# Modulation spread through the projections, and output product, second norm and router logits in one stage by tiles

### What does this kernel compute?

```python
for layer in range(DEPTH):
    need_ctx = layer < DEPTH - 1
    mod = jnp.split(jax.nn.silu(c) @ ada_w[layer] + ada_b[layer], 6, axis=-1)   # 1024 x 6144, for c and for c_ctx
    hl = _rms(x, norm1_g[layer]) * (1.0 + sc1) + sh1
    hc = _rms(ctx, norm1_g[layer]) * (1.0 + csc1) + csh1
    y_ctx, y_lat = _token_mixers(hc, hl, ...)          # begins with h @ w_in + b_in, ends with y @ w_out
    x = x + g1 * y_lat
    x = x + g2 * _expert_choice_ffn(_rms(x, norm2_g[layer]) * (1.0 + sc2) + sh2, ...)
    # the same for ctx where need_ctx

def _expert_choice_ffn(h, router_w, w_gate, w_up, w_down):
    cap = 2 * n // 16                                  # 128 latent, 32 context tokens for each expert
    aff = jax.nn.softmax(h @ router_w, axis=-1)
    gate, idx = lax.top_k(jnp.swapaxes(aff, 1, 2), cap)
    ...
```

### What was edited?

The 24 modulation panels are cut in two parts. The first 2048 columns of layer 0 (four panels, 8 MB) come first, loaded by rows. The other 20 panels, eight of layer 0 and all twelve of layer 1, are worked out inside the projections of layer 0, one after about every twentieth of their work: eight matmuls with a stationary operand of 32 columns (30 of them zero), four side by side at column positions 0, 32, 64 and 96 of the array, and one more matmul that adds the four strips. Norm 1 and the projections become one stage, in which the first groups' transposes and products alternate, and in layer 1 the first weight panels and the biases are loaded before the stage before has ended. Output product, norm 2 and logits become one stage: each tile is multiplied, added, squared, scaled, transposed and multiplied by the router weights (already scaled by the modulation) while the next tile's product runs; the first expert's gate weights are loaded there too. The top-k works on two halves of 512 latent tokens in 32 rows (the context's in 16 more), and the two sorted lists of 128 are then merged by comparing one with the other reversed. Nothing changes in the recurrences, the attention and the experts but where weights lie.

```diff
+        FRONT = [(0, 2), (2, 4), (6, 4)]
+        FM_SEQ = [2, 3, 0, 1, 4, 5, 6, 7, 8, 9]
+        MODS = [(0, n) for n in range(4, 12)] + [(1, n) for n in range(12)]
+        FIRST = [(0, 2), (2, 2), (4, 2), (6, 1), (7, 1)]
...
+            head = int(upto[5])
+            at_mod = [int(np.searchsorted(upto, head + (c + 0.3) * (upto[-1] - head) / (len(MODS) + 0.6))) for c in range(len(MODS))] if l == 0 else []
+            after = {m: c for c, m in enumerate(at_mod)}
...
+            def load_mod(e, c):
+                ml, n = MODS[c]
+                w = a["ada_w"][ml].rearrange("(k p) n -> p k n", p=P)
+                if c:
+                    e.wait_ge(S("ada_mm"), 4 + c)
+                else:
+                    e.wait_ge(S("norm_ss"), g0 + 3)
+                    e.wait_ge(S("ada_row"), 4)
+                for h in range(2):
+                    e.dma_start(halves[h], w[:, 4 * h:4 * h + 4, n * 512:(n + 1) * 512]).then_inc(S(f"ada_w{h}"), 16)
+                if c:
+                    e.wait_ge(S("ada_row"), 4 + c)
+                if c == early:
+                    e.wait_ge(S("fm_mm"), fb + len(fm))
+                e.dma_start(aux(c)[2][0:2, :], a["ada_b"][ml, n * 512:(n + 1) * 512].partition_broadcast(2)).then_inc(S("ada_b"), 16)
+
+            def store_mod(e, c):
+                ml, n = MODS[c]
+                e.wait_ge(S("ada_row"), 4 + c + 1)
+                e.dma_start(modd[2 * ml:2 * ml + 2, n * 512:(n + 1) * 512], aux(c)[1][0:2, :]).then_inc(S("mod_out"), 16)
+
+            def before(e):
+
+                biases(e)
+                for q in range(2):
+                    load_f(e, q)
+
...
+                    for i, (k, n) in enumerate(FIRST):
+                        e.dma_start(first[:, k:k + n, :], w[:, k:k + n, 0:2048]).then_inc(S(f"ada_w{i}"), 16)
+                        if i == 2:
+                            load_x(e, 0)
+                        if i == 1:
...
+                def partial(m):
+
+                    if m in after:
+                        c = after[m]
+                        if c:
+                            e.wait_ge(S("ada_row"), 4 + c)
+                        for h in range(2):
+                            e.wait_ge(S(f"ada_w{h}"), 16 * (c + 2))
+                            for k in range(4):
+                                mm = e.matmul(ps[32 * k:32 * k + 32, 7, :], cT[:, 4 * h + k, :], halves[h][:, k, :], start=h == 0, stop=h == 1,
+                                              skip_group_check=True, tile_position=(0, 32 * k))
+                        mm.then_inc(S("ada_mm"), 1)
+                    if m - 1 in after:
+                        c = after[m - 1]
+                        e.wait_ge(S("ada_cp"), c + 1)
+                        e.matmul(ps[0:2, 7, :], K("pick"), aux(c)[0], start=True, stop=True).then_inc(S("ada_sum"), 1)
+
+                if l == 0:
+                    e.wait_ge(S("c_silu"), 2)
+                    for i, (k0, nk) in enumerate(FIRST):
+                        e.wait_ge(S(f"ada_w{i}"), 16)
+                        for k in range(k0, k0 + nk):
+                            for n in range(4):
+                                mm = e.matmul(ps[0:2, n, :], cT[:, k, 0:2], first[:, k, 512 * n:512 * n + 512], start=k == 0, stop=k == KD - 1)
+                                if k == KD - 1:
+                                    mm.then_inc(S("ada_mm"), 1)
+                    turn(0, range(4))
+                    e.wait_ge(S("ada_row"), 4)
+                    for m in range(16):
+                        mm = e.transpose(ps[:, 0, 2 * m:2 * m + 2], row0[0:2, m * P:(m + 1) * P], ident[0:2, 0:2])
+                    mm.then_inc(S("ada_t"), 1)
+                    e.wait_ge(S("ada_t"), 2)
+                    turn(0, range(4, KD))
+                else:
+                    turn(0, range(KD))
+                if l == 0:
+                    feature(0)
+                turn(1, range(KD))
+                for m in range(1 - l, 3 - l):
+                    feature(m)
+                turn(2, range(KD))
+                for m in range(3 - l, len(fm)):
+                    feature(m)
+                    partial(m)
+                for m, (n, j, c0, c1) in enumerate(tm):
+                    if m == 0:
...
+            shift = V(46464, (2 * NE,))
             jo = 0 if l == 0 else JC
             nout = NJ - jo
             ob = (0, NJ)[l]
...
-                    if m == 0:
-                        e.wait_ge(S("wo_in"), 48 * (l + 1))
                     if m >= 2:
                         e.wait_ge(S("wo_p"), ob + m - 1)
                     for n in range(2):
+                        if m == 0:
+                            e.wait_ge(S(f"wo_in{n}"), 16 * (l + 1))
                         for k in range(KD):
                             y = yt[m % 2][:, k, :] if k < 4 else TM[:, j, 256 + P * (k - 4):256 + P * (k - 3)]
                             mm = e.matmul(ps[:, 2 + 2 * (m % 2) + n, :], y, wo[:, k, n * 512:(n + 1) * 512], start=k == 0, stop=k == KD - 1)
                     mm.then_inc(S("wo_mm"), 1)
-                for m, j in enumerate(range(jo, NJ)):
+
...
+                def turn_n(m):
+                    e.wait_ge(S("xn_done"), nb + ob + m + 1)
+                    if m:
+                        for b in range(2):
+                            e.wait_ge(S(f"norm_h{b}"), hb + ob + m)
+                    for k in range(KD):
+                        mm = e.transpose(ps[:, 6 + k // 4, (k % 4) * P:(k % 4) * P + P], pt[m % 2][:, k * P:(k + 1) * P], ident)
+                    mm.then_inc(S("norm_t"), 1)
+
+                def logits(m):
+                    s = 0 if jo + m < JC else 1
+                    for b in range(2):
+                        e.wait_ge(S(f"norm_h{b}"), hb + ob + m + 1)
+                    o = ps[:, 1, NE * (jo + m):NE * (jo + m) + NE]
+                    e.matmul(o, ones[0:1, :], shift[0:1, NE * s:NE * s + NE], start=True, stop=False, skip_group_check=True)
+                    for k in range(KD):
+                        mm = e.matmul(o, nt[m % 2][:, k, :], rwa[s][:, k, :], start=False, stop=k == KD - 1, skip_group_check=True)
+                    mm.then_inc(S("rt_l"), 1)
...
+                turn(0)
+                for m in range(1, nout):
+                    turn(m)
+                    prod(m - 1)
+                    if m == 1:
+                        e.wait_ge(S("rw_in"), 48 * (l + 1))
+                        for s in range(2):
+                            for k in range(KD):
+                                mm = e.matmul(ps[0:1, 1, 256 + NE * s:256 + NE * s + NE], AB[:, 1, s, 1, k:k + 1], rw[:, k, :], start=k == 0, stop=k == KD - 1,
+                                              skip_group_check=True)
+                        mm.then_inc(S("wo_r"), 1)
+                        e.wait_ge(S("wo_r"), 4 * l + 3)
+                    if m >= 3:
+                        logits(m - 3)
                     if m >= 2:
-                        e.wait_ge(S("wo_y"), ob + m - 1)
-                    for k in range(4):
-                        y = (YM if k < 2 else YH)[:, j, P * (k % 2):P * (k % 2) + P]
-                        mm = e.transpose(ps[:, m % 2, k * P:(k + 1) * P], y, ident)
-                    mm.then_inc(S("wo_t"), 1)
-                    if m:
-                        prod(m - 1, j - 1)
-                prod(nout - 1, NJ - 1)
+                        turn_n(m - 2)
+                prod(nout - 1)
+                logits(nout - 3)
+                turn_n(nout - 2)
+                logits(nout - 2)
+                turn_n(nout - 1)
+                logits(nout - 1)
...
+                def scaled(m):
+                    e.wait_ge(S("norm_rs"), nb + ob + m + 1)
+                    e.tensor_scalar(pt[m % 2], xt[m % 2], rs[:, m:m + 1], float(D) ** 0.5, ALU.mult, ALU.mult).then_inc(S("xn_done"), 1)
...
+                for m in range(nout):
+                    j = jo + m
+                    if m == 1:
+                        e.wait_ge(S("wo_r"), 4 * l + 2)
+                        e.tensor_copy(shift[0:1, :], ps[0:1, 1, 256:256 + 2 * NE]).then_inc(S("wo_r"), 1)
                     e.wait_ge(S("wo_mm"), ob + m + 1)
                     if m >= 2:
-                        e.wait_ge(S("wo_x"), ob + m - 1)
+                        e.wait_ge(S(f"xn_out{m % 2}"), 16 * (ob // 2 + m // 2))
                     b = 2 + 2 * (m % 2)
                     e.tensor_tensor(pt[m % 2], ps[:, b:b + 2, :].rearrange("p b c -> p (b c)"), G1[:, 0 if j < JC else 1, :], ALU.mult)\
                      .then_inc(S("wo_p"), 1)
...
+                e.wait_ge(S("rt_step"), 4 * l + 3)
+                for j in range(4):
+                    mm = e.transpose(ps[0:NR, 4, P * j:P * j + P], AT[:, j, 0:NR], ident)
                 mm.then_inc(S("rt_t"), 1)
-                e.wait_ge(S("rt_step"), 4 * l + 3)
...
+                for h in range(2):
```

(246 more changed lines are left out.)

408 lines of the change are left out of this document (193 added, 215 removed).

### What does the profiler show before the change?

The page is one execution under the profiler, slowest core; times in us unless marked ns, Lnnn a source line. Parts: engine busy times, 40 slices in busy tenths (PEclk is TensorE's granted clock), DMA queues, the critical chain, the costliest instruction groups (busy, mean ns, idle before and its releaser), DMA issues. The chain is left out here.

```text
span 5003.2 us, 53885 instructions
## 1 busy us (share of the span) xinstructions
PE 4205.2 (84%) x21864; PEld 2980.6 (60%) x21864; DVE 1567.6 (31%) x3075; ACT 1032.8 (21%) x2084; POOL 622.4 (12%) x709
## 2 busy tenths in 40 slices
PE   7799677779979669999999599657688984699998
PEld 1468567646654239999999358557455542344444
DVE  0101566555541421111111101566555514311110
ACT  0200112156640201111111100121356611000000
POOL 1000225410000010001000000226300000000000
PEclk9899755679999889999999799755799997899999
DMA  6111000000011567777775211000000024589896
GB/s 238 48 34 31 2 2 1 12 1 1 1 51 72 189 225 253 250 253 237 250 241 176 70 43 31 2 2 1 12 1 1 1 93 185 178 312 319 312 313 218
DMA packets 310550, 582.82 MB, mean 116 GB/s; under 512 B 29416, under 2 KB 64232, under 8 KB 310376
## 3 DMA queue, kind: packets, MB, share of 16 engines
q1 hardware_dynamic: 299632, 542.76, 30.9%
q0 software_dynamic: 10752, 37.75, 3.5%
HBM read 542.64 MB, written 37.85 MB: 116 GB/s over the span
## 5 line engine op out<-in xcount | busy, mean ns | idle before, releaser
L1874 PE MATMUL ps<-arena 128*128 128x160 f32 x4096 | 561.2, 300 | 3.7 <-DVE arena L1967 3.7
L1874 PEld LDWEIGHTS ps<-arena 128*128 128x128 f32 x4096 | 558.9, 191 | 4.0 <-issue 3.8
L1910 PE MATMUL ps<-arena 128*128 128x512 f32 x1024 | 444.7, 595 | 2.9 <-DVE arena L1967 2.9
L1513 PE MATMUL ps<-arena 96*128 96x512 f32 (+1 forms) x800 | 337.6, 559 | 50.3 <-ACT arena L1263 47.8
L414 PE MATMUL ps<-arena 128*128 128x256 f32 (+3 forms) x1856 | 379.4, 368 | 0.0
L414 PEld LDWEIGHTS ps<-arena 128*128 128x128 f32 x1856 | 335.6, 192 | 43.8
L406 PE MATMUL ps<-arena 128*128 128x512 f32 (+1 forms) x896 | 334.1, 536 | 29.2 <-DMA arena<-in_w_in 29.2
L1910 PEld LDWEIGHTS ps<-arena 128*128 128x128 f32 x1024 | 195.4, 191 | 249.3 <-issue 249.3
L1263 ACT ACTIVATE arena<-ps,small 128x512 f32<-128x512 f32 (+1 forms) x400 | 275.8, 696 | 318.5 <-DVE small L1432 303.7
L1116 PE MATMUL ps<-arena 64*128 64x64 f32 (+1 forms) x2160 | 222.1, 397 | 126.1 <-POOL arena L884 97.4
L1116 PEld LDWEIGHTS ps<-arena 64*128 64x128 f32 x2160 | 217.0, 308 | 131.6 <-issue 106.1
(11 more groups left out here) (301 smaller groups left out, 4733.3 us busy)
## 6 DMA issues: line engine op xcount, KB each, us to landing
arena<-in_ex_w_gate SPq DMA_DIRECT2D x64, 2048.0 KB, 7.8
arena<-in_ex_w_up SPq DMA_DIRECT2D x64, 2048.0 KB, 12.8
arena<-in_ex_w_down SPq DMA_DIRECT2D x64, 2048.0 KB, 9.7
arena<-in_ada_w SPq DMA_DIRECT2D x24, 2048.0 KB, 8.2
arena<-in_w_in SPq DMA_DIRECT2D x20, 512.0 KB, 5.6
arena<-in_w_out SPq DMA_DIRECT2D x2, 4096.0 KB, 12.9
arena<-xres SPq DMA_DIRECT2D x4, 2048.0 KB, 8.6
xnd<-arena SPq DMA_DIRECT2D x4, 2048.0 KB, 6.6
```

The source lines that it names most:

```text
L1513: e.matmul(ps[:, k, 0:w], QT[q_no(j) % 2][0:DQK, h, :], KT[0:DQK, h, 512 * k:512 * k + w], start=True, stop=True)\
L1874: mm = e.matmul(ps[:, 3 + f % 3, 256 * n:256 * n + tw], w[:, k, f * P:(f + 1) * P], XT[:, k, 0:tw], start=k == 0, stop=k == KD - 1)
L1910: mm = e.matmul(ps[:, 2 + 2 * h + n, :], XT[:, k, 0:P], w[:, k, 512 * h:512 * h + 512], start=k == 0, stop=k == KD - 1)
```

### How long did it take before?

| stage | layer 0, us from the span's start | length | layer 1 | length |
|---|---|---|---|---|
| modulation | 0 to 115 | 115 | scales alone | |
| norm 1 | 115 to 161 | 46 | 2771 to 2816 | 45 |
| projections | 161 to 546 | 385 | 2816 to 3174 | 358 |
| recurrences, attention | 546 to 1476 | 930 | 3174 to 4023 | 849 |
| output product | 1476 to 1640 | 164 | 4023 to 4158 | 135 |
| norm 2 | 1640 to 1687 | 47 | 4158 to 4198 | 40 |
| router (and modulation 1) | 1687 to 1836 | 149 | 4198 to 4284 | 86 |
| experts | 1836 to 2771 | 935 | 4284 to 5003 | 719 |

### Did it help?

The kernel now needs 5.3% less time.

The kernel after takes 4744.34 us (median of four, 4739.24 to 4745.4), the one before 5006.85 us beside it; the ratio is 0.9471, 95% interval 0.9455 to 0.9488, 262 us less.

The account below looks back on a forecast made before the run. It took TensorE to bound projections and output product, VectorE layer 1's router, latencies the norms; gains of 103 + 40 + 20 + 30 + 36 = 229 us took 5006 to about 4777; predicted 4775 us, 8 times in 10 between 4735 and 4855.

Parts of the forecast that it names:

- the serial case: Layer 0's projections: column strips run one after another, 7.7 us a panel, 103 us more, 4880 us; chance one in ten.
- layer 0's front: Modulation, norm 1 and projections of layer 0: end at 510 us instead of 546, 36 us gained.
- The router of layer 0: Layer 0's router: twelve modulation panels leave TensorE and the top-k stays, 149 to about 46 us, 103 gained.
- The top-k: Both routers: a round over 512 affinities takes 2.0 us instead of 3.88 over 1024, sixteen rounds 33 us instead of 62.
- The 13 us for softmax, transposes and merge: Both routers: 13 us added to the top-k's 33 us, giving about 46 us a router.
- layer 1's router: Layer 1's router: falls from 86 to about 46 us as the logits move ahead, 40 us gained.
- Output product with norm 2: Output stages: ten tiles of about 18 us and a tail of 12 in layer 0; about 10 us gained per layer.
- The front of layer 1: Layer 1's norm 1 and projections: overlapped norm and weights loaded ahead gain about 30 us.
- start at 62 us: Layer 0's front: 8 MB of modulation come first, so the projections start near 62 us.
- Transposes and tail: Layer 0's front: 25 us allowed for them in the front's end at 510 us.
- The strongest way to a slower kernel: Layer 0's projections: besides serial strips, 20 panels' single-buffered loads, 8 us each, wholly exposed: 160 us more, 5040 us.

Follow-up runs that it names:

- the first half alone: Kernel before with modulation moved in and ahead of the projections and norm 1 joined to them; output product, norm 2, router otherwise as before: 4872.95 us.
- the second half alone: Kernel before with output product, norm 2 and logits in one stage and top-k in halves; modulation, norm 1, projections as before: 4909.64 us.

### Why was the prediction right?

4775 us were forecast, 4744.34 measured, within the range of 4735 to 4855 and 31 us lower. Several terms missed, in both directions, and some were given without a working. The parts, point by point.

**The main cause of the gain: the 24 modulation panels left the places where a stage waited for them, and cost TensorE half as much in all; stages in which it stood idle were folded into others.** Of the 266 us by which the profiled span fell, 97 are busy time of TensorE, nearly all of it the panels', and 169 are time in which it stood idle. With the panels moved and norm 1 joined to the projections, but nothing else, the kernel gained 134 of the 262 us (4872.95 us). Before, the panels cost TensorE 177 us, twelve in a stage of their own and twelve in layer 0's router, which they held at 148.8 us. After, the first four take 30.4 us, 7.6 each and no cheaper than before, and twenty run inside the projections at 2.81 us each, 56 us.

That these twenty are cheap is due to the four column positions: with the same matmuls all at one position the kernel took 4850.2 us, 106 more, and the stage of the projections grew by 102.5 us, twenty times the 5.12 us by which eight such matmuls differ (6.98 against 1.86). The prediction had 2.6 us a panel and 7.7 for the serial case, and gave the latter one chance in ten; 2.81 and 7.9 (6.98 and the adding matmul's 0.95) were measured. On packing narrow matmuls, the Trainium skill ("TensorE: Matmul & The Clock Gate", Part 3, measured speedup) has 2.38 times for three column tiles of 32 columns by 512; this trace agrees in kind, and shows 3.75 times for four of them in float32.

In layer 0's front, 47.9 us shorter, the panels give back only some 12: their stage of 115 us for twelve has become 46.4 us to the end of the fourth and 56 more, now for all 24. The rest is norm 1 and the wait for the projections' first weights, which run beside other work. This split is read from the traces; no run moved the panels without joining norm 1.

**The router of layer 0, 103 us forecast, 105.5 measured.** The reading was that the panels on TensorE, not the top-k, held this stage. It was right: before, the top-k ended 48 us before the transposes behind the last panel began. What held the stage were the panels' multiplications and 24.3 us in which TensorE waited for the panels' transfers. The 105.5 us fall into three steps, each with a run behind it: the panels gone, the logits and the full-width top-k kept, the stage took 99.7 us (49.1 less); the logits moved into the output stage too, 75.8 (23.9 less); the top-k halved too, 43.3 (32.5 less). With the top-k halved and the logits moved but the panels kept, it took 119.4 us, and the top-k ended 67 us before those transposes: its halving brought that stage nothing that can be seen. The stage changed hands, from the panels on TensorE (116 of 149 us busy) to VectorE (38 of 43), and the shorter top-k pays only behind that change. That is why the two halves of the change alone gave 134 and 97 us (4873.0 and 4909.6 us), 32 less than the whole.

**The top-k.** A round over half the width was estimated at 2.0 us from the 3.88 before; it took 2.29. The 13 us for softmax, transposes and merge were too many (sixteen rounds took 36 us of the 43.3), and the two errors cancelled in part, by luck: 46 forecast, 43.3 and 42.9 measured. With the full-width top-k put back, the kernel took 4808.3 us, and the two router stages were 32.5 and 25.9 us longer. Of the 43.8 us that layer 1's router gained, 40 forecast, the other 17.9 are left for the logits, which moved into the output stage.

**Output product with norm 2, 10 us a layer forecast, 13.5 and 13.0 measured.** A tile was sized at 18 us, and took 16.9 to 17.3: the nine short matmuls of the logits take 2.1 us (1590.28 to 1592.40) and the eight transposes 0.9. The chain from a tile's sum to its scaled rows (square, power, scale) runs beside the next tile's product and does not show.

**The front of layer 1, 30 forecast, 29.5 measured.** The prediction named the two causes, the overlapped norm and the weights loaded ahead, and gave the 30 without a working, so that the number came out is in part luck. TensorE's wait for the first weight panels, 29.2 us over both layers in the page of before (14.6 in each), is 1.8 after, all of it in layer 0. So half of the 29.5 is that wait, and the other half is left for the overlapped norm.

**What missed is the size of one term, and some that were not in the sum.** The projections of layer 0 were to start at 62 us, for which the prediction shows no working; they started at 52.8. Only the first 16.1 us of these are a wait for transfers. Then TensorE multiplied the four panels without a gap until 46.4 us, at the same 7.6 us a panel as in the old stage (two panels every 15.2 us), and 6.4 us of transposing and scaling followed. The transfers ran at 312 GB/s over the 52.8 us, against 245 GB/s in the old stage between 8 and 111 us, but after the first 16.1 us TensorE waited for none of the 8 MB, so their pace did not set the start of the projections. Transposes and tail cost some 7 us less than the 25 allowed, the panels 4 more than 52: 498.1 us instead of 510, 12 of the 37 us by which the sum of gains was short. Another 12.6 us come from stages that the forecast had left alone. In the experts of layer 0 TensorE had the first gathered rows 8.1 us into the stage instead of 11.3; the weights of the first down product, whose load used to begin there, were loaded before. This was not tried alone, but the other traces go the same way: with the first half alone and with the full-width top-k, where these weights are loaded ahead too, it was 7.8 and 8.9 us, and with the second half alone, where they are not, 11.0. The 3.1 and 4.7 us in recurrences and attention are no effect of the change that the runs can show (see below). The routers and output stages, 2.5 to 3.8 us better each, are the rest.

**The strongest way to a slower kernel did not come.** Each panel's load begins only when the matmuls of the one before have ended, but the panels lie 13.5 to 21.0 us apart and a half of one lands in 7.1 us (median), so TensorE is busy 441.7 of 445.3 us there.

### What carries over to other kernels?

Work of two or so columns that costs a full matmul per step belongs in parallel column positions of the array, and then between other matmuls of a stage that TensorE bounds, where its transfers have time: twenty panels cost 56 us there, where twelve had held a stage each time. Ask of each stage which work ends last in it before shortening another: the same halved top-k brought nothing that can be seen while the panels' work ended some 67 us behind it, and 32.5 us once they had gone. And a high transfer rate does not say that transfers set the pace: while 312 GB/s arrived, TensorE waited for none of the panels' weights after the first 16.1 us, and only its own rows show that.

### What did the runs show of the hardware that was not expected?

Stages whose code is the same took different times in the profiled executions. The HGRN2 recurrence of layer 1 took 202.2 us in the kernel after and 208.7 us with the full-width top-k put back, with the same 1208 matmul records; the windows of the kernel with the full-width top-k and then of the kernel after:

```profile
3179.20:3387.90 208.70, 143.60 (x1208) 139.67 (x1208) 126.46 (x176) 53.00 (x92) 105.28 (x97) 0.58 0.01 2
```

```profile
3144.50:3346.70 202.20, 134.87 (x1208) 130.96 (x1208) 126.29 (x176) 52.83 (x92) 104.97 (x97) 0.61 0.01 2
```

VectorE, ScalarE and GpSimd did the same work in the same time; TensorE's records are 9 us longer at a granted clock of 0.58 instead of 0.61, so a larger part of this stage, in which TensorE waits often, ran at 1.2 GHz rather than 2.4. Over the five kernels besides that of before, recurrences and attention took 927.3 to 933.5 us in layer 0 and 844.8 to 854.5 in layer 1. Whether this goes with the kernel or with the single execution, one profile of each can't tell. Gains of under 10 us that are read from the whole time can be of this kind; the 102.5 us by which the projections' stage grew with one column position are far outside it.
